# The feed-forward loops' split products, ordered by kind instead of by row block

## The edit

In the nine looped steps of both networks the matmuls of a tile are put in another order. Before, each row block k issued its three products together. After, a tile goes over all its row blocks with low weights by high rows, then over all with high weights by low rows, then over all with high by high. The first and last steps, the mixer and the embedding keep the old order. The number and shapes of the matmuls and their weight loads, the waits and the order of the tiles are the same in the program.

```diff
@@ -988,13 +988,44 @@
+            def by_pass(f, i, off, ks, weights, rows):
+
+                bank_at(i * STEP, off)
+                dst = ps[:, off % BANKS, 0:C]
+                for w, x in ((1, 0), (0, 1), (0, 0)):
+                    for k in range(ks):
+                        mm = eng.matmul(dst, weights(k)[w], rows(k)[x],
+                                        start=(w, k) == (1, 0), stop=(w, x, k) == (0, 0, ks - 1))
+                mm.then_inc(psum_full, 1)
+
+            def gate_passes(f, i, c):
+
+                for t in range(4):
+                    s, h = SPECS[t]
+                    if c == 0 and h == 0:
+                        wide_ready(f, i, s)
+                    by_pass(f, i, gate_tile(f, i, c, t), KT, lambda k: wide(s, k, h),
+                            lambda k: (x_hi[:, k, cols(c)], x_lo[:, k, cols(c)]))
+
+            def down_passes(f, i, c):
+
+                eng.wait_ge(a_lo_done, i * (NC * G) + (NI * NC * G * f + 2 * c + 2))
+
+                def part(t, m):
+                    sl = slice(t * D + m * P, t * D + m * P + P)
+                    return wd_hi[:, sl], wd_lo[:, sl]
+
+                for m in range(KT):
+                    by_pass(f, i, down_tile(f, i, c, m), G, lambda t: part(t, m),
+                            lambda t: (a_hi[:, t, cols(c)], a_lo[:, t, cols(c)]))
+
             def ffn_step(f, i):
 
                 for c in range(NC):
-                    gate_products(f, i, c)
+                    gate_passes(f, i, c)
                 down_ready(f, i)
                 for c in range(NC):
-                    down_products(f, i, c)
+                    down_passes(f, i, c)
```

## The program it belongs to

```python
D_MODEL = 1024
D_FF = 2816
def swiglu_ffn(x, w_gu, w_down):
    gu = x @ w_gu
    gate, up = jnp.split(gu, 2, axis=-1)
    return (jax.nn.silu(gate) * up) @ w_down

def decoder_layer(...):
    x = x + 0.5 * rmsnorm(swiglu_ffn(rmsnorm(x, ffn1_pre_g[l]), ...), ffn1_post_g[l])
    x, cb, lcb, hl = mixer_block(x, ...)
    x = x + 0.5 * rmsnorm(swiglu_ffn(rmsnorm(x, ffn2_pre_g[l]), ...), ffn2_post_g[l])
    ...
```

## The kernel as it stood

| | |
|---|---|
| time, median of 3 runs | 2086.84 us (2083.25 to 2094.78) |
| profiled execution | 2094.25 us, span 2092.3 us |
| TensorE busy | 2057.9 us (98%), 13,041 matmuls |
| TensorE weight loads | 2043.9 us (98%), 13,041 |
| VectorE busy | 1182.6 us (57%) |
| ScalarE busy | 679.5 us (32%) |
| mean granted TensorE clock | 0.992 of full speed |

### Profiler output for the unedited kernel

The page is one execution under the profiler, slowest core; times in us unless marked ns, Lnnn a source line. Parts: engine busy times, 40 slices in busy tenths (PEclk is TensorE's granted clock), DMA queues, the critical chain, the costliest instruction groups (busy, mean ns, idle before and its releaser), DMA issues. The chain is left out here.

```text
span 2092.3 us, 34476 instructions
## 1 busy us (share of the span) xinstructions
PE 2057.9 (98%) x13041; PEld 2043.9 (98%) x13041; DVE 1182.6 (57%) x2365; ACT 679.5 (32%) x1401; POOL 72.3 (3%) x112
## 2 busy tenths in 40 slices
PE   7999999999999999999999999999999999999998
PEld 7999999999999999999999999999999999999997
DVE  5643555355534579438685765344534454458876
ACT  5321222122222244217684532111221222124555
POOL 0000000000000002330000000000000000000000
PEclk9999999999999999999799999999999999999999
DMA  5180111011101101331121311011101110121212
GB/s 167 61 118 23 60 60 50 10 60 60 58 12 50 60 1 51 75 79 25 41 74 53 98 61 55 16 50 60 60 10 50 60 60 13 47 81 35 68 41 104
DMA packets 153277, 116.17 MB, mean 56 GB/s; under 512 B 72648, under 2 KB 143628, under 8 KB 153200
## 3 DMA queue, kind: packets, MB, share of 16 engines
q1 hardware_dynamic: 117728, 108.41, 16.7%
q10 hardware_dynamic: 33424, 5.67, 2.0%
q0 software_dynamic: 2048, 1.06, 0.3%
HBM read 105.96 MB, written 9.15 MB: 55 GB/s over the span
## 5 line engine op out<-in xcount | busy, mean ns | idle before, releaser
L856 PE MATMUL ps<-x_hi,w_lo 128*128 128x352 f32 x2688 | 887.6, 330 | 8.0 <-DVE x_lo L2175 4.4
L858 PE MATMUL ps<-x_hi,w_hi 128*128 128x352 f32 x2688 | 865.9, 322 | 0.0
L857 PE MATMUL ps<-x_lo,w_hi 128*128 128x352 f32 x2688 | 865.9, 322 | 0.0
L856 PEld LDWEIGHTS ps<-x_hi,w_lo 128*128 128x128 f32 x2688 | 508.6, 189 | 11.2 <-DVE x_lo L2175 5.9
L857 PEld LDWEIGHTS ps<-x_lo,w_hi 128*128 128x128 f32 x2688 | 509.4, 189 | 0.0
L858 PEld LDWEIGHTS ps<-x_hi,w_hi 128*128 128x128 f32 x2688 | 507.0, 189 | 0.0
L856 PE MATMUL ps<-a_hi,wd_lo 128*128 128x352 f32 x1104 | 357.4, 324 | 0.4 <-DVE a_lo L2240 0.4
L857 PE MATMUL ps<-a_lo,wd_hi 128*128 128x352 f32 x1104 | 354.2, 321 | 0.0
L858 PE MATMUL ps<-a_hi,wd_hi 128*128 128x352 f32 x1104 | 354.2, 321 | 0.0
L2288 DVE TENSOR_TENSOR acc<-ps,acc 128x352 f32<-128x352 f32 x480 | 250.3, 523 | 83.8 <-PE ps L858 77.8
L2223 DVE TENSOR_TENSOR tmp_u<-ps,rstd_pre 128x352 f32<-128x352 f32 x132 | 68.9, 524 | 337.0 <-PE ps L858 337.0
(11 more groups left out here) (225 smaller groups left out, 1583.7 us busy)
## 6 DMA issues: line engine op xcount, KB each, us to landing
raw<-in_ffn_w_gu_dram SPq DMA_DIRECT2D x88, 512.0 KB, 3.5
rawd<-in_ffn_w_down_dram SPq DMA_DIRECT2D x22, 1024.0 KB, 7.5
raw<-in_w_in_dram SPq DMA_DIRECT2D x16, 512.0 KB, 3.9
raw<-in_w_out_dram SPq DMA_DIRECT2D x16, 512.0 KB, 3.9
raw<-in_ple_w_gate_dram SPq DMA_DIRECT2D x16, 512.0 KB, 3.5
toeplitz<-rev ACTq DMA_DIRECT2D x8, 512.0 KB, 8.3
x_in<-in_x_prompt_dram SPq DMA_DIRECT2D x4, 512.0 KB, 9.5
toep_first<-toeplitz SPq DMA_DIRECT2D x32, 64.0 KB, 2.2
```

Of the source, the lines that this page charges most:

```text
L856: eng.matmul(dst, wl, xh, start=first, stop=False)
L857: eng.matmul(dst, wh, xl, start=False, stop=False)
L858: return eng.matmul(dst, wh, xh, start=False, stop=last)
```

## Measured

Change in run time: +1.1%.

The kernel takes 2111.26 us (median of 10 runs, 2101.90 to 2118.44) against 2083.52 us (2081.27 to 2094.78): a ratio of 1.0107, 95% interval 1.0082 to 1.0132. It is slower by 1.1%, where no difference was forecast. The profiled execution took 2106.59 us, with a span of 2104.4 us.

What follows compares the result with a forecast made beforehand. The prediction took TensorE to bound the loops, with 7,776 matmuls at 158.9 ns (1,236 us) before and after and nothing changed outside. The sum of 0 us gave 2,087 us, range 2,079 to 2,096 us.

Steps and rivals of the forecast that it cites:

- TensorE bounds the loops: In both loop stretches TensorE is busy throughout at 2.4 GHz: 3,840 matmuls start in 610.00 us, 158.9 ns each.
- number, shapes, waits and tiles stay: In the loops no matmul is added or removed; a gate tile still takes 3.8 us, and waits see the same times.
- The step that failed: In the 18 looped steps, 7,776 matmuls at 158.9 ns take 1,236 us before and after, a change of 0 us.
- The rival that it named: In the loops, 2,592 third products take 0.19 us, not 0.159: about 80 us more, 2,167 us; slower by over 0.5%: chance 0.08.
- The scatter: For the whole kernel, the range 2,079 to 2,096 us was put at about the scatter of the runs before.

## Looking back

### Why the prediction was wrong

The main cause: in the new order the same matmuls follow each other more slowly, without a wait between them. The mean distance from one start to the next in the loops went from 158.93 to 161.65 ns, and 7,776 looped matmuls times 2.72 ns are 21.1 us; the two loops took 21.1 us more, and the fastest runs of the two kernels differ by 20.6 us. No wait and no other engine takes part. What the runs show of the reason is that the order acts together with the places of the rows in memory, and that repeated weights have no share in it. By which mechanism stays open.

- That TensorE bounds the loops and is busy throughout was right: 610.00 us of 610 us before and after, clock 1.00.
- That number, shapes, waits and tiles stay was right; the loops gained no wait.
- The step that failed: a matmul was said to cost 158.9 ns whatever stands next to it, so that the sum of the change was 0 us. Of the neighbours only the weights were weighed, and not the rows. That number was an average of 155, 156, 159, 161 and 162 ns in a pattern of six, and the new order has another pattern, of 165, 158, 159 and 164 ns. The timeline, rounded to 10 ns, showed 0.16 us everywhere, and the prediction read that as equal cost; 1.7% per matmul can't be seen there.
- The rival that it named, that repeated weight loads are cheaper and that losing them costs up to 80 us, had the right direction and the wrong mechanism. Row by row with no repeated weights the kernel took 2084.0 us, at 158.9 ns a matmul; with two repeats in three 2084.5 us, also 158.9 ns; with the low weights taken over all row blocks first and the repeats of the high ones kept, 2095.3 us and 160.4 ns.
- That where the rows stand has a part, and not the order alone, was shown from both sides. With high and low rows stored alternately, the kernel in its old order went from 2083.2 to 2101.1 us (160.8 ns), and in the new order it took 2090.1 us (159.5 ns).
- That a step of the rows' address has a fixed price was not shown. With every matmul of the new order reading the first row block's rows, and the weights going on, the three chunks of 352 tokens ran at 161.1, 158.5 and 160.0 ns. With the weights held and the rows going on it was 161.65 ns in the first network and 159.46 ns in the second, from the same instructions.
- The scatter was underrated. Besides the 21.1 us, five of the ten runs after the change stand about 12 us above the other five, at a lower mean clock (0.989 to 0.992), against two of ten before; this makes the medians differ by 27.7 us. The profiled execution before had 27.3 us at 1.2 GHz in the mixer, and its time between the two loops was 13.1 us longer than after the change. This comes and goes with either kernel (in one set of 16 runs of the kernel before, in nine), and no run shows that the change brings it.

The Trainium skill, TensorE: Matmul & The Clock Gate, section "Step-by-step: what each phase is for", states that rows and weights come through two independent read ports: "Loading the next tile's weights doesn't steal SBUF read bandwidth from the running matmul." The traces show loads and matmuls side by side, with both busy for all of the 610.00 us and a load at 188 to 189 ns before and after; that the loads cost the matmuls nothing no run shows, as none goes without them. The same page, section "Back-to-back issue gap", gives N / 2.4 + 2.5 ns at the full clock as the gap of matmuls taken alone, and says that in a stream of loads and matmuls both set the spacing. An estimate by its formula for 352 columns is 149.2 ns, and no looped matmul came that close in any run: the spacings are 154 to 168 ns, and the measurement decides.

Not settled: by which mechanism order, places and what ran before set the spacing. The rows of neighbouring blocks stand 4,224 bytes apart, an odd multiple (33) of 128. A step of that size with every matmul gives 161.65 ns, with every third 158.93 ns, and steps of 8,448 bytes give 159.5 ns, so an even or odd multiple of 128 bytes fitted these three. It does not fit the rest: with no step of the rows within a kind the first chunk was at 161.1 ns. The last looped step is followed by code that is the same with and without the change, and its first 90 matmuls ran at 158.9, 160.0 or 161.2 ns, by what the loop before it had done (the new order, low weights first, rows held). Other strides were not tried, and no run changes the state in which a loop is entered and nothing else.

### What to carry to other kernels

When TensorE is saturated, reordering its matmuls is not free even with all counts, shapes and waits equal: divide a long busy window, one that lies wholly in the loop, by its matmul count, before and after, since a timeline at 10 ns hides 2.7 ns that thousands of matmuls turn into 20 us. Keeping the products that read the same row block together was the better order here, by 1%, and it went with the layout: storing the high and low rows alternately cost the old order 18 us, where the new order had cost 21 us. So measure order and layout of the moving operand together, and split a mean by chunks before a theory is taken from it: 159.8 ns was here the mean of 161.1, 158.5 and 160.0.

### What the runs showed of the hardware that was not expected

- The distance from one matmul to the next of the same shape takes values from 154 to 168 ns at the full clock, in patterns that repeat to within 1 or 2 ns: 161 161 156 161 155 159 row by row, 165 158 159 164 by kind. They go on through changes of tensor, after a break of a few matmuls at some tiles.
- The spacing depends on where the moving rows stand: the old order went from 158.9 to 160.8 ns and the new one from 161.65 to 159.5 ns when high and low rows were stored alternately. With the rows held at the first block it took three values by chunk of tokens, 161.1, 158.5 and 160.0 ns.
- Repeating a weight load saves nothing: 158.9 ns with no, one or two repeats in three.
- The same instructions on the same addresses can run at several spacings: with the weights held the loop ran at 161.65 ns in the first network and 159.46 ns in the second, and the step behind the first loop started at 158.9, 160.0 or 161.2 ns, by what the loop had done.
- In some executions of either kernel the granted clock drops to 1.2 GHz for 27.3 us in the mixer. In all ten profiled executions TensorE waits 1.5 us for ScalarE at the same matmul there; the clock fell within 1.6 us of the end of that wait in five of them (for 27.3 us in three, for 3.4 us in two) and stayed in the other five. The first row is of the kernel before, where it fell at 989.6 us, the second of the kernel after, where it stayed at 2.4 GHz:

```profile
988.70 0.43 PE L856 MATMUL ps_aux<-xc_hi,gw_lo 128*128 128x352 f32 x1 [1.50 <-ACT lru_i L1763]
```

```profile
999.46 0.43 PE L856 MATMUL ps_aux<-xc_hi,gw_lo 128*128 128x352 f32 x1 [1.50 <-ACT lru_i L1794]
```
